# Squared keys in two float32r parts, low-rank gate tile in four column groups with a new opening order, first GLA output ahead of a modulation pair

## The edit

- The squared keys, which were one float32 tensor, are written as a float32r part and the float32r rest; the sums over 64 channels are then four float32r products in place of two float32 ones. In the first head they come one step later.
- The low-rank gate tile is computed in plain float32 from `n_full`, in four column groups: group c holds 32 columns of weights (16 used) and takes tokens 256c to 256c+255. `z` multiplies it by `gkw` in two row groups. The splits of the tile and of `gkw` are gone.
- The opening multiplies `gv` 0, `u` 0 first, then the lagged `gk` 0, then `lr`; VectorE's order at steps 1 and 2 is changed, and the squares of x lie in six buffers instead of four.
- VectorE takes the first GLA output ahead of a pair of modulation rows.

```diff
@@ -75,7 +75,7 @@
 LR_GROUPS = (0, 32, 64, 96)
-LR_XLO, LR_GLO, LR_LO = LR_GROUPS[1:]
+LR_COLS, LR_T = P // len(LR_GROUPS), T // len(LR_GROUPS)
@@ -97,7 +97,7 @@
 RAW, HI = 5, 3
-STARTUP = ("lr", ("gv", 0), ("u", 0))
+STARTUP = (("gv", 0), ("u", 0))
 X_PARTS = ((0, 2), (2, 4), (4, 6), (6, 7), (7, 8))
@@ -260,8 +260,7 @@
     d_diag = hl.new("d_diag", [HC, HC])
-    gkw = con.new("gkw", [P, GLA_HEADS * GLA_DK])
-    gkw_split = con.new("gkw_split", [P, GLA_HEADS * GLA_DK], F32R)
+    gkw = con.new("gkw", [P, 2, GLA_HEADS * GLA_DK])
     lam_pr = con.new("lam_pr", [P, 2])
@@ -311,7 +310,8 @@
     c_row = st.new("c_row", [1, D])
-    lr_w = st.new("lr_w", [P, KD, P], F32R)
+    lr_w = st.new("lr_w", [P, KD, LR_COLS])
+    squares = [x_sq[:, k] for k in range(4)] + [n_full[:, 0], n_full[:, 1], x_sq[:, 0], x_sq[:, 1]]
     lr_raw = st.new("lr_raw", [P, KD, GLA_LR])
@@ -344,7 +344,7 @@
     g_v = gl.new("g_v", [P, 2, 8, P])
-    g_lr = gl.new("g_lr", [P, T], F32R)
+    g_lr = gl.new("g_lr", [P, LR_T])
     g_eb = gl.new("g_eb", [P, 2, T - NEAR])
@@ -360,8 +360,10 @@
     d_sq = nc.alloc_sbuf_tensor_at("d_sq", [P, T], F32, offset=BASE + df.at)
+    d_sql = nc.alloc_sbuf_tensor_at("d_sql", [P, T], F32R, offset=BASE + df.at)
     df.at += 4 * T
     d_var = nc.alloc_sbuf_tensor_at("d_var", [P, T], F32, offset=BASE + df.at)
+    d_sqh = nc.alloc_sbuf_tensor_at("d_sqh", [P, T], F32R, offset=BASE + df.at)
     d_rs = nc.alloc_sbuf_tensor_at("d_rs", [P, T], F32, offset=BASE + df.at + 4 * T)
@@ -427,7 +429,7 @@
     for name, _, _ in tiles:
-        if name == STARTUP[2]:
+        if name == STARTUP[1]:
             slots.append((pX, s("pX_full"), s("pX_free"), 1))
@@ -582,14 +584,10 @@
-        g.memset(lr_w[:].bitcast(F32), 0.0).then_inc(s("lr_w_done"), 1)
+        g.memset(lr_w[:], 0.0).then_inc(s("lr_w_done"), 1)
         pool.wait_ge(s("lr_w_done"), 1)
         pool.wait_ge(s("lr_in"), 16)
-        lo = slice(LR_LO, LR_LO + GLA_LR)
-        for r0 in (LR_LO, *LR_GROUPS[:-1]):
-            g.tensor_copy(lr_w[:, :, r0:r0 + GLA_LR], lr_raw[:]).then_inc(s("lr_w_done"), 1)
-        pool.wait_ge(s("lr_w_done"), 2)
-        g.tensor_tensor(lr_w[:, :, lo], lr_raw[:], lr_w[:, :, lo].bitcast(F32), SUB).then_inc(s("lr_w_done"), 1)
+        g.tensor_copy(lr_w[:, :, 0:GLA_LR], lr_raw[:]).then_inc(s("lr_w_done"), 1)
@@ -709,17 +707,14 @@
             n = number[name]
-            if name == "lr":
-                product(slots[n][0], lr_w, h_hi, k, start=(k == 0), halves="h_hi_ready" if k == 0 else None)
-                return
-            product(slots[n][0], hi_place(prefix_tiles.index(n)), h_hi, k, start=(k == 0))
+            product(slots[n][0], hi_place(prefix_tiles.index(n)), h_hi, k, start=(k == 0),
+                    halves="h_hi_ready" if k == 0 and name == STARTUP[0] else None)
             product(slots[n][0], w_lo[:, raw_of(n)], h_hi, k)
...
             n = number[name]
-            w = lr_w if name == "lr" else hi_place(prefix_tiles.index(n))
-            ins = product(slots[n][0], w, h_lo, k, stop=(k == KD - 1))
+            ins = product(slots[n][0], hi_place(prefix_tiles.index(n)), h_lo, k, stop=(k == KD - 1))
             if k == KD - 1:
@@ -786,23 +781,24 @@
                 pe.wait_ge(s("sq_added"), n + 1 + hf * (n == KD // 2 - 1))
-                ins = mm(pY[:, hf * HALF:(hf + 1) * HALF], ones[:], x_sq[:, 2 * n % 4, hf * HALF:(hf + 1) * HALF],
+                ins = mm(pY[:, hf * HALF:(hf + 1) * HALF], ones[:], squares[2 * n][:, hf * HALF:(hf + 1) * HALF],
                          start=(n == 0), stop=(n == KD // 2 - 1))
...
                     ins.then_inc(s("ss_summed"), 1)
-            if n < 2:
+            if n == 0:
                 ins.then_inc(s("sum_used"), 1)
...
-            pe.wait_ge(s("lr_split"), 1)
-            pe.wait_ge(s("gkw_ready"), 1)
+            pe.wait_ge(s("small_in"), 48)
+            freed(pe, "lr")
             dst = start_tile(("z", i))
-            for hf in range(2):
-                ins = mm(dst[:, hf * HALF:(hf + 1) * HALF], gkw_split[:, i * P:(i + 1) * P], g_lr[:, hf * HALF:(hf + 1) * HALF],
-                         start=True, stop=True)
+            for n in range(2):
+                for hf in range(2):
+                    r, t0 = slice(64 * hf, 64 * hf + 64), LR_T * (2 * hf + n)
+                    ins = mm(dst[:, t0:t0 + LR_T], gkw[r, n, i * P:(i + 1) * P], g_lr[r, :], start=True, stop=True)
             ends(("z", i), ins)
@@ -936,7 +932,18 @@
-        pe.wait_ge(s("lr_w_done"), len(LR_GROUPS) + 2)
+        def low_rank(k):
+
+            pe.wait_ge(s("nrm_full"), k + 1)
+            for c, r0 in enumerate(LR_GROUPS):
+                ins = mm(slots[number["lr"]][0][r0:r0 + LR_COLS, 0:LR_T], lr_w[:, k, :], n_full[:, k % 2, LR_T * c:LR_T * (c + 1)],
+                         start=(k == 0), stop=(k == KD - 1))
+            if k == KD - 1:
+                ends("lr", ins)
+            else:
+                ins.then_inc(s("lr_read"), 1)
+
+        pe.wait_ge(s("lr_w_done"), 2)
         pe.wait_ge(s("lam_exp"), 1)
@@ -944,18 +951,20 @@
             for n, name in enumerate(STARTUP):
-                if k == 0 and n:
-                    pe.wait_ge(s("w_first"), n)
-                elif k == 1 and n:
-                    pe.wait_ge(s("w_split"), n)
+                if k == 0:
+                    pe.wait_ge(s("w_first"), n + 1)
+                elif k == 1:
+                    pe.wait_ge(s("w_split"), n + 1)
                 with_hi(name, k)
-            if k == 1:
-                pe.wait_ge(s("w_split"), 3)
-            if k:
+            if k > 1:
                 split_products(LAGGED, k - 1)
+            low_rank(k)
             pe.wait_ge(s("h_ready"), k + 1)
...
                 with_lo(name, k)
+            if k == 1:
+                pe.wait_ge(s("w_split"), 3)
+                split_products(LAGGED, 0)
             if k == 0:
@@ -1042,9 +1051,13 @@
                 pe.wait_ge(s("g_o_copied"), GLA_HEADS)
-            pe.wait_ge(s("d_sqk_ready"), h + 1)
-            for hf in range(2):
-                ins = mm(pX[:, hf * HALF:(hf + 1) * HALF], half_ones[:], d_sq[:, hf * HALF:(hf + 1) * HALF], start=True, stop=True)
+            pe.wait_ge(s("d_sqk_ready"), 2 * h + 1)
+            for n, part in enumerate((d_sqh, d_sql)):
+                if n:
+                    pe.wait_ge(s("d_sql_ready"), h + 1)
+                for hf in range(2):
+                    half = slice(hf * HALF, (hf + 1) * HALF)
+                    ins = mm(pX[:, half], half_ones[:].bitcast(F32R), part[:, half], start=(n == 0), stop=(n == 1))
             ins.then_inc(s("d_ssk_full"), 1)
@@ -1092,7 +1105,7 @@
                 halo_total(h - 1)
-            mid = {4: lambda: k_sums(h)}
+            mid = {4 if h else 5: lambda: k_sums(h)}
             if h:
@@ -1190,13 +1203,13 @@
                     act.wait_ge(s(f"x_in{n}"), 16)
-            if k in (4, 6):
-                act.wait_ge(s("sum_used"), k // 2 - 1)
-            elif k in (5, 7):
-                act.wait_ge(s("sq_added"), k // 2 - 1)
+            if k == 6:
+                act.wait_ge(s("sum_used"), 1)
+            elif k == 7:
+                act.wait_ge(s("sq_added"), 1)
             halves = ((0, HALF), (HALF, T)) if k == KD - 1 else ((0, T),)
             for t0, t1 in halves:
-                act_(x_sq[:, k % 4, t0:t1], xT[:, k, t0:t1], ACT.Square).then_inc(s("sq_ready"), 1)
+                act_(squares[k][:, t0:t1], xT[:, k, t0:t1], ACT.Square).then_inc(s("sq_ready"), 1)
             if k == 1:
@@ -1233,6 +1246,7 @@
                 act.wait_ge(s("h_ready"), k - 1)
+                act.wait_ge(s("lr_read"), k - 1)
             act_(n_full[:, k % 2, :], xT[:, k, :], ACT.Identity, scale=t, bias=b).then_inc(s("nrm_full"), 1)
@@ -1312,7 +1326,7 @@
         src = full(act, "lr")
-        act_(g_lr[:], src[:], ACT.Copy).then_inc(s("lr_hi"), 1)
+        act_(g_lr[:], src[:, 0:LR_T], ACT.Copy).then_inc(free("lr"), 1)
         value_rows(0)
@@ -1412,6 +1426,7 @@
             freed(act, ("dk", h))
+            act_(d_sqh[:], d_k[:], ACT.Square).then_inc(s("d_sqk_ready"), 1)
             act_(d_sq[:], d_k[:], ACT.Square).then_inc(s("d_sqk_ready"), 1)
@@ -1606,11 +1621,11 @@
-            buf = 2 * n % 4
+            total, other = squares[2 * n], squares[2 * n + 1]
             for hf in range(2 if n == KD // 2 - 1 else 1):
...
                 dve.wait_ge(s("sq_ready"), 2 * n + 2 + hf)
-                TT(x_sq[:, buf, c], x_sq[:, buf, c], x_sq[:, buf + 1, c], ADD).then_inc(s("sq_added"), 1)
+                TT(total[:, c], total[:, c], other[:, c], ADD).then_inc(s("sq_added"), 1)
@@ -1706,17 +1721,19 @@
         lo(0)
+        normed(2)
         modulation(1)
...
             low_part(i, 1, KD).then_inc(s("w_split"), 1)
+        lo(1)
         low(2)
-        for k in range(1, KD):
+        modulation(2)
+        for k in range(2, KD):
             if k < KD - 1:
...
             lo(k)
-            if k == 6:
-                low(3)
```

(25 more changed lines are left out.)

## The computation

```python
h = rms_norm(x, norm1_g) * (1 + sc1) + sh1          # sc1, sh1, ... = silu(c) @ ada_w + ada_b
gq, gk, gv, gr, glr, su, dq, dk, dv, gates = split(h @ w_in)

# gated linear attention: glr has 16 columns, gk_w is 16 x 256
log_a = log_sigmoid(glr @ gk_w + gk_b) / 16
b = cumsum(log_a over chunks of 64)                 # q * exp(b), k * exp(-b), states, rms_norm, silu(gr)
...
# differential attention: 4 heads x 2 x 64
k = rms_norm(dk.reshape(..., 4, 2, 64), k_g)        # needs the sum of squares over each 64 channels
...
x = x + gt1 * (merged(o_gla, o_s5, o_diff, sigmoid(gates)) @ w_out)
x = x + gt2 * conv_gated_mlp(rms_norm(x, norm2_g) * (1 + sc2) + sh2)
```

## Where the time went without the edit

| | |
|---|---|
| time, 3 runs | 568.41, 591.8, 591.74 us |
| the profiled execution | 568.47 us, its span 566.7 us |
| cores | 562.6 to 566.7 us, granted clock 0.991 to 0.999 |
| PE busy | 550.8 us (97%) |
| PE weight loads | 474.7 us (84%) |
| DVE busy | 378.4 us (67%) |
| ACT busy | 222.8 us (39%) |
| POOL busy | 67.0 us (12%) |
| chain that ended last | PE 91%, DVE 4%, ACT 2%, DMA 1% |

### Its profile

The page is one execution under the profiler, slowest core; times in us unless marked ns, Lnnn a source line. Parts: engine busy times, 40 slices in busy tenths (PEclk is TensorE's granted clock), DMA queues, the critical chain, the costliest instruction groups (busy, mean ns, idle before and its releaser), DMA issues.

```text
span 566.7 us, 9464 instructions; the slowest of 8 cores (562.6 to 566.7 us)
## 1 busy us (share of the span) xinstructions
PE 550.8 (97%) x3696; PEld 474.7 (84%) x3696; DVE 378.4 (67%) x936; ACT 222.8 (39%) x366; POOL 67.0 (12%) x126
## 2 busy tenths in 40 slices
PE   8789999998999999999999999999999999999996
PEld 6468888887888887777877878999999999999884
DVE  5799958997695739787784986763033176555782
ACT  4665542611251125344245342323212354333761
POOL 2000000001031100310111101210100013222200
PEclk9899999999999999999999999999999999999998
DMA  8996253814357451544452126776799899999881
GB/s 232 332 344 202 75 150 112 242 57 118 112 126 220 124 188 64 167 126 145 153 159 58 38 113 204 264 233 205 236 293 327 261 311 324 322 326 329 282 290 37
DMA packets 33214, 111.92 MB, mean 198 GB/s; under 512 B 3857, under 2 KB 6737, under 8 KB 32786
## 3 DMA queue, kind: packets, MB, share of 16 engines
q1 hardware_dynamic: 24562, 87.27, 47.4%
q0 software_dynamic: 6848, 22.71, 13.6%
q10 hardware_dynamic: 1760, 1.33, 1.0%
HBM read 107.23 MB, written 2.90 MB: 194 GB/s over the span
## 4 chain that ended last, share of the span: by engine, by line
PE 91%; DVE 4%; ACT 2%; DMA 1%; issue 1%; POOL 0%; DVEq 0%; ACTq 0%; POOLq 0%
PE pB L705 23%; PE pA L753 12%; PE pB L753 10%; PE pA L705 8%; PE pX L1170 5%; PE pY L753 4%; PE pB L767 2%; PE pA L767 2%; PE pY L705 2%; PE pX L705 2%; PE pB L775 1%; PE pY L1025 1%; DMA ada_ring<-in_ada 1%; PE pX L1047 1%; PE pX L995 1%; PE pY L789 1%
## 5 line engine op out<-in xcount | busy, mean ns | idle before, releaser
L705 PE MATMUL pB<-h_hi,w_lo 128*128 128x512 f32 x208 | 63.8, 394 | 0.0
L705 PE MATMUL pB<-h_hi,w_hi 128*128 128x512 f32 x176 | 59.6, 420 | 0.0
L705 PE MATMUL pB<-h_lo,w_hi 128*128 128x512 f32 x176 | 55.5, 397 | 0.0
L1656 DVE CUSTOM_DVE_ANT_0 ada_ring<-ada_ring,c_bc 128x1024 f32<-128x1024 f32 x34 | 40.2, 1218 | 15.5 <-DMA ada_ring<-in_ada 15.1
L705 PEld LDWEIGHTS pB<-h_hi,w_lo 128*128 128x128 f32 x208 | 39.2, 189 | 8.8
L753 PE MATMUL pA<-h_q,w_raw 128*128 128x130 f32 x320 | 39.9, 277 | 0.1
L705 PEld LDWEIGHTS pB<-h_lo,w_hi 128*128 128x128 f32 x176 | 33.5, 190 | 7.5
L753 PEld LDWEIGHTS pA<-h_q,w_raw 128*128 128x128 f32 x320 | 37.5, 190 | 2.1 <-issue 1.6
L705 PEld LDWEIGHTS pB<-h_hi,w_hi 128*128 128x128 f32 x176 | 31.0, 190 | 9.1 <-issue 4.0
L641 POOL DMA_DIRECT2D ada_ring<-in_ada x16 | 11.5, 721 | 172.6 <-DVE mod_raw L1656 132.3
L753 PE MATMUL pB<-h_q,w_raw 128*128 128x130 f32 x224 | 27.9, 277 | 0.2 <-ACT g_vT L1288 0.2
(11 more groups left out here) (473 smaller groups left out, 1171.8 us busy)
## 6 DMA issues: line engine op xcount, KB each, us to landing
w_raw<-in_w_in SPq DMA_DIRECT2D x52, 512.0 KB, 5.4
w_raw<-in_w_up SPq DMA_DIRECT2D x44, 512.0 KB, 6.7
ada_ring<-in_ada POOLq DMA_DIRECT2D x16, 1024.0 KB, 6.3
down_raw<-in_w_down SPq DMA_DIRECT2D x22, 512.0 KB, 7.2
ada_place<-in_ada SPq DMA_DIRECT2D x6, 1024.0 KB, 23.4
w_raw<-in_w_branch SPq DMA_DIRECT2D x12, 512.0 KB, 5.8
w_raw<-in_w_out SPq DMA_DIRECT2D x8, 512.0 KB, 6.7
xT<-in_x SPq DMA_DIRECT2D x3, 1024.0 KB, 9.8
```

Source lines behind the costliest of these rows:

```text
L705: ins = mm(dst[:, hf * HALF:(hf + 1) * HALF], w[:, k, :], h[:, k, hf * HALF:(hf + 1) * HALF], start=start, stop=stop)
L1656: return v.tensor_tensor_reduce(out=tile, in0=tile, in1=c_bc[:], scale=1.0, scalar=0.0, op0=MUL, op1=ADD, accum_out=mod_raw[:, n:n + 1])
```

## Timing with the edit

The kernel now needs 0.9% more time.

The changed kernel took 573.03 us (median of 10 runs, 570.71 to 598.0); the kernel before, run beside it, 591.77 us (median of 10, 567.77 to 615.06). What remains is 570.7 to 576.3 us in eight runs against 567.8 and 568.4 us in two: a ratio of 1.009, interval 1.0046 to 1.0134, so the change made the kernel slower by about 0.9%. A second measurement, with nine runs against 17 (in the experiments), gave 0.5%.

The account below looks back on a forecast made before the run. TensorE was taken to set the pace (97% busy), with VectorE's 4.89 us pacing the opening's steps after the change. Savings 2 + 1 + 3.2 - 0.7 + 0.5 = 6 us off 568.4 us gave 562.4 us, range 557 to 587 us.

Parts of the forecast that it names:

- fit in the slack: Key squares: the added ScalarE square (1.06 us) and VectorE subtraction cost nothing, since head 0's sums come one step later.
- Low-rank tile in four column groups: Opening's contraction step: four overlapping groups take about 0.45 us plus 0.15 us for switches, cutting 5.10 to about 4.75 us.
- The strongest way to the other side: Column groups run one after another, 1.7 us per step; opening grows 7 us, time 573 us; slower overall given 0.04.
- Opening: Start of the kernel: 3 us saved, 2 us from later steps and 1 us from squares no longer waiting for TensorE.
- the later steps: Opening's later contraction steps, shortened to VectorE's 4.89 us pace: 2 us saved by the end of the opening.
- squares of x that no longer wait: Opening: squares no longer wait 2.13 us for TensorE; 1 us of it counted, as DMA share is about 1.0 then.
- moves little work: Opening: the new order of products was said to move little work itself, and got no saving of its own.
- Sums of squared keys: Attention heads: four float32r halves at 0.92 us replace float32 records at 1.73 us; 0.8 us in each of four heads, 3.2 us.
- Gate products: Product of z with gkw: four float32 products in two row groups take about 0.9 us against 0.56; 0.7 us lost over both calls.
- First GLA output ahead of a modulation pair: Value windows: the earlier first output saves perhaps 0.5 us of an idle.

## Afterwards

### Why the prediction was wrong

The prediction was 562.4 us, 6 us below the 568.4 us of before; the kernel took 571 to 574 us in most runs, 0.9% slower (interval 0.5% to 1.3%, from two runs of before), and 0.5% slower (0.2% to 0.7%) when it was measured again against 17. That is inside the stated 557 to 587 us, but the other way than forecast.

**The main cause is a wait that the prediction did not have.** It held that the added square on ScalarE and subtraction on VectorE, which split the squared keys in two parts, "fit in the slack", and put them at nothing. In the second attention head there was no slack on VectorE's side. The next pair of modulation rows is asked for once VectorE has used the last one; VectorE must multiply it before the maxima of the scores, and TensorE's halo scores (14 records of 4 columns) need those maxima. The subtraction (1.22 us) moved the request from 13.8 to 14.9 us after the copy of the keys begins (core 3 of each kernel), the shorter sums brought TensorE 0.8 us closer, and the pair is used 5.3 to 8.4 us after its request, depending on the core. These 1.9 us used up the margin: in the kernel before even 8.0 us from request to use gave no wait, in the changed kernel TensorE waited whatever that time was beyond 6.0 us (8.40 us gave 2.37, 8.10 gave 2.07, 6.95 gave 0.91). On the slowest core it waited 2.07 us, and the granted clock then stood at half for 10 us. Against the fastest core of before, that core was 0.4 us late ahead of the wait, 2.6 us at the halo scores and 7.4 us ten microseconds later, when the clock was back: 7.0 us lost, more than all that the change saves. With the pair multiplied in the third head instead the kernel took 565.9 to 567.3 us and no core waited; with the squared keys alone put into the kernel before it took 571.3 to 571.7 us and three cores waited; with the squared keys undone, 568.1 and 568.6 us and none did, though there no pair took more than 5.9 us. The time is that of the slowest of eight cores, so a wait that met three to five of the eight cores in each of the four profiles with the squared keys split and the pair in place is paid in nearly every run.

**Low-rank tile in four column groups: the overlap right, the pace right by luck.** The forecast was 0.45 us for the four groups and 0.15 us for the switches from and to the other number format. The groups took 0.57 us to the next product, and the pairs of halves on either side of them 0.10 and 0.11 us more than the usual 0.46 us: 0.78 us in all. The steps went from 5.10 to 4.88 us, and not to 4.75 us with VectorE's 4.89 us as the limit: TensorE had no idle time in them, and on a core that had lost time to the clock it stayed 4.2 us behind the activations of every slice. That its own step and VectorE's pace came out alike is chance, and a core that falls behind there cannot catch up. The strongest way to the other side, groups one after another at 1.7 us and a time of 573 us, did not occur; that the kernel took about that time has another reason. The Trainium skill, page "TensorE: Matmul & The Clock Gate", section "Part 3: Packing small matmuls", says that products in distinct column groups run concurrently; the trace agrees, with eight records in 0.57 us to the next product.

**Opening: size near on the best core, largely given back on the others.** Of 3 us forecast (2 us from the later steps, 1 us from squares of x that no longer wait), 2.74 us appeared between the fastest cores, where the clock held; over all eight cores the first gate product came 0.9 us earlier on average (79.0 against 79.8 us). The parts were not those of the sum. Only 0.2 us had been won at the first product behind the second step's idle time (41.13 against 41.31 us), five steps shorter by 0.2 us gave 1.1 us, and the rest, 1.5 us, came from the new order, of which the prediction said that it "moves little work": the low-part products of the step before, which stood behind that idle time (41.31 to 42.80 us), now run ahead of it. The idle time itself, 2.2 us, was in the kernel before too (2.2 to 2.8 us); there the clock fell to half behind it on two of eight cores, and on five others at 20 us, ahead of the dense products. In the changed kernel it fell behind it on seven of eight cores in the one profile and on three in a second. Why it falls there more often stays open. Nine small constant products in that idle time and the pair moved gave a clock of 1.0 between 40 and 50 us on all eight, and the kernel took 563.2 and 564.4 us, some 2 us less than with the pair moved alone. That is close to the forecast 562.4 us, but takes two edits that the change does not have. Filled alone, with the wait in the second head left in, it gained nothing that could be measured (571.9 against 572.4 us).

**Sums of squared keys: 3.2 us forecast, 1.9 us measured.** Three heads gave 0.70 to 0.81 us as computed; in the third head VectorE had its S5 tables first, TensorE waited 0.89 us for the rest part, and that head lost 0.37 us.

**Gate products: 0.7 us forecast, 1.4 us measured.** The term was mis-sized: each of the two calls, eight float32 records, took 1.07 us until the next product, where the two halves took 0.46 and 0.55 us; 0.9 us had been forecast. The remaining 0.3 us went to the products beside them.

**First GLA output ahead of a modulation pair: 0.5 us, measured 0 to 3 us.** On the fastest core of before there was nothing to gain. On its slowest, the pair's late landing did at 138 us just what it does in the changed kernel at 271 us:

```profile
135.65 1.23 DVE L1656 CUSTOM_DVE_ANT_0 ada_ring<-ada_ring,c_bc 128x1024 f32<-128x1024 f32 x1 [3.54 <-DMA ada_ring<-in_ada]
...
138.44 0.35 PE L914 MATMUL pX<-g_qd,g_kinv 64*128 64x2 f32 x2 [1.45 <-DVE s_Yp L1916]
...
140.95 1.06 PE L705 MATMUL pB<-h_hi,w_hi 128*128 128x512 f32 x2
```

That core lost 3.1 us there, and four others waited 0.3 to 0.9 us. The changed kernel took the output first and no core waited: it removed one such place and opened another. No run changed this order alone. The mechanism was in the profile of before, and the prediction read only its own terms from it, not which core was slowest and why.

### What to carry to other kernels

Where an engine holds a transfer's consumer ahead of work that TensorE needs, the transfer's longest landing over all cores counts, not its median: put such consumers behind the work that is waited for, and before adding even one microsecond to that engine, follow the chain of request, landing and use. Where two engines come out at the same pace by estimate, look for idle time before saying which one sets it. A short wait of TensorE may cost several times its length through the clock, and on a chip with eight cores the slowest one pays it in almost every run. Compare the cores of one profile with each other before predicting: their spread shows which waits are on the edge.

### What the runs showed of the hardware

- TensorE waited 2.07 us at 271.8 us and for 10 us after ran two halves in 0.85 us instead of 0.46 us: the level of 1.2 GHz in place of 2.4 GHz. The 2.07 us cost 4.8 us more. At this place all twelve cores that waited 1.08 us or more, in the four executions with the squares split and the pair in place, showed a fall after it, some 3 to 14 us long; one that waited 0.91 us did not, and of two that waited 0.6 us one did. The length of the fall did not follow that of the wait: 14 us behind 1.10 us, 7 us behind 2.37 us. The Trainium skill, page "TensorE: Matmul & The Clock Gate", section "Part 1: The HAM clock gate", names the same two levels as the idle and the busy state of the clock; the 0.78 granted over 23 us of that core is a mean over both.
- The idle 2.2 us of the opening was followed by a fall on seven of eight cores in one execution of the changed kernel and on three in another, with the same instructions; in the kernel before, 2.2 to 2.8 us at the same place was followed by one on two of eight. With nine small products in it no core fell behind it in either of two executions; one core of the second had fallen at 37 us, before it.
- The time from the request of 1 MB of modulation rows to its use differed between the cores of one execution: 5.5 us on core 3 and 8.1 us on core 2 of the changed kernel. In the kernel before and in both profiles of the changed one, each pair of neighbouring cores (0 and 1, 2 and 3, 4 and 5, 6 and 7) had one core at 5.2 to 5.5 us and one at 6.2 to 8.4 us, and not always the same one.
